# Mixer tables in blocks of four powers, double-buffered mixer inputs, and the gate moved per 512-token tile into the last passes

**Trace summary.** How to read it: one execution, slowest core, us unless ns; L and a number is a source line. 1 busy time by engine, 2 the same in 40 slices (tenths; PEclk the granted TensorE clock), 3 DMA queues, 4 the chain that set the end, 5 groups by cost and what they waited for, 6 DMA issues and landing times.

```text
span 2806.3 us, 30729 instructions; the slowest of 8 cores (2786.1 to 2806.3 us)
## 1 busy us (share of the span) xinstructions
PE 2212.9 (79%) x10004; PEld 912.0 (32%) x10004; DVE 1113.3 (40%) x2598; ACT 903.7 (32%) x1626; POOL 236.4 (8%) x360
## 2 busy tenths in 40 slices
PE   5756998796886987999984586789304799999998
PEld 2323433342332332443431121222101343444443
DVE  2112245547446446424243365642342333342421
ACT  2312332333333323334233243345422232232310
POOL 1000000000000000000000615531000000000000
PEclk9978999999999988999996698899757899999999
DMA  9989755474574655544322813320235335335352
GB/s 204 209 195 225 155 155 151 122 200 102 143 179 102 178 144 138 169 146 146 94 95 71 246 26 96 87 65 16 75 67 144 104 114 174 114 129 163 111 164 85
DMA packets 123595, 371.89 MB, mean 133 GB/s; under 512 B 26032, under 2 KB 43568, under 8 KB 120624
## 3 DMA queue, kind: packets, MB, share of 16 engines
q1 hardware_dynamic: 100144, 282.10, 33.3%
q0 software_dynamic: 23296, 87.83, 15.7%
HBM read 345.13 MB, written 86.62 MB: 154 GB/s over the span
## 4 chain that ended last, share of the span: by engine, by line
PE 49%; DVE 18%; DMA 15%; ACT 6%; issue 5%; SPq 5%; POOL 1%; DVEq 1%; ACTq 0%; POOLq 0%
PE ps L369 12%; PE ps L350 10%; PE ps L356 9%; DMA wguB<-wgu 3%; DMA wgu<-i_ffn_wgu 3%; DMA ycat<-ysD 2%; PE ps L1781 2%; DMA wdB<-wd 2%; PE ps L1372 2%; PE ps L1348 2%; DMA mixc<-i_mixc 1%; DVE hs L908 1%; DVE act L392 1%; DVE yn L1687 1%; SPq L1276 1%
## 5 line engine op out<-in xcount | busy, mean ns | idle before, releaser
L350 PE MATMUL ps<-hbf,wgu 128*128 128x512 bf16 x1408 | 361.6, 403 | 134.4 <-DVE act L392 93.8
L369 PE MATMUL ps<-act,wd 128*128 128x512 bf16 (+1 forms) x1408 | 331.1, 388 | 24.9 <-DMA wd<-i_ffn_wd 24.9
L356 PE MATMUL ps<-hbf,wgu 128*128 128x512 bf16 x1344 | 323.9, 385 | 0.0
L392 DVE TENSOR_TENSOR act<-ps,sil 128x512 bf16<-128x512 f32 (+1 forms) x176 | 121.3, 689 | 381.3 <-PE ps L356 224.6
L350 PEld LDWEIGHTS ps<-hbf,wgu 128*128 128x128 bf16 x1408 | 139.5, 102 | 327.0 <-issue 196.3
L1463 ACT ACTIVATE PT<-ps 128x1024 bf16<-128x1024 f32 (+3 forms) x160 | 143.1, 895 | 271.0 <-PE ps L1351 270.9
L369 PEld LDWEIGHTS ps<-act,wd 128*128 128x128 bf16 (+1 forms) x1408 | 138.6, 100 | 216.3 <-issue 72.4
L356 PEld LDWEIGHTS ps<-hbf,wgu 128*128 128x128 bf16 x1344 | 133.9, 100 | 166.8 <-issue 14.5
L350 PE MATMUL ps<-hbf_d,wgu_d 128*128 128x512 bf16 x704 | 172.3, 389 | 14.8 <-DVE hbf_d L1908 14.8
L380 ACT ACTIVATE sil<-ps 128x512 f32<-128x512 f32 (+1 forms) x176 | 104.2, 592 | 204.0 <-PE ps L350 189.1
L369 PE MATMUL ps<-act_d,wd_d 128*128 128x512 bf16 x704 | 160.1, 380 | 0.0
(11 more groups left out here) (304 smaller groups left out, 2769.7 us busy)
## 6 DMA issues: line engine op xcount, KB each, us to landing
wgu<-wguB SPq DMA_DIRECT2D x147, 512.0 KB, 4.5
wgu_d<-wguB SPq DMA_DIRECT2D x84, 512.0 KB, 3.8
wd<-wdB SPq DMA_DIRECT2D x56, 704.0 KB, 5.1
wd_d<-wdB SPq DMA_DIRECT2D x32, 704.0 KB, 4.2
xs<-i_xT SPq DMA_DIRECT2D x8, 2048.0 KB, 13.2
wgu<-i_ffn_wgu POOLq DMA_DIRECT2D x21, 512.0 KB, 18.6
wguB<-wgu SPq DMA_DIRECT2D x21, 512.0 KB, 17.0
wguB<-i_ffn_wgu POOLq DMA_DIRECT2D x21, 512.0 KB, 8.6
```

The costliest lines, as they stand in the source:

```text
L350: i = e.matmul(pg, lhsT=wt[:, k, 0:128], rhs=F["hbf"][:, k, :], start=k == 0, stop=k == 7)
L356: i = e.matmul(pu, lhsT=wt[:, k, 128:256], rhs=F["hbf"][:, k, :], start=k == 0, stop=k == 7)
L369: i = e.matmul(P[d % 4], lhsT=F["wd"][0:fs, s, f, :], rhs=F["act"][0:fs, f, :], start=f == 0, stop=f == NF - 1)
L392: e.tensor_tensor(out=F["act"][0:fs, f, :], in0=up, in1=F["sil"][0:fs, f % 2, :], op=ALU.mult).then_inc(*DVs.up("act", p, f))
```

**Starting point.**

- time, median of three runs: 2816.37 us (2811.95 to 3000.11)
- the profiled execution: 2807.91 us, its slowest core's span 2806.3 us
- spans of the eight cores: 2786.1 to 2806.3 us
- busy: PE, DVE, ACT, POOL: 79%, 40%, 32%, 8%
- stages in the profiled core: first layer to 1544 us, attention to 1987 us, gate to 2088 us, second layer to the end

**Reference program.**

```python
x = x + 0.5 * swiglu(rms_norm(x, ffn1_norm), w_gate, w_up, w_down)
c_q_in, c_kv_in, k_r, u = split(rms_norm(x, mix_norm) @ w_in)
y_mla = mla_mixer(c_q_in, c_kv_in, k_r, positions, ...)   # causal attention, 4 heads
# s5 branch: a complex diagonal recurrence per group of 16 channels
x_t = a * x_{t-1} + bbar @ u_t          # a = exp((a_re + i a_im) * dt), 64 states, 32 groups
y_t = Re(c @ x_t) + d * u_t
g = gelu(y);  y_ssm = g * sigmoid(g @ w_glu + b_glu)
x = x + concat(rms_norm(y_mla), rms_norm(y_ssm)) @ w_o
x = x + memory_cross_attention(rms_norm(x, xattn_norm), mem, ...)
x = x + 0.5 * swiglu(rms_norm(x, ffn2_norm), ...)
```

**Modification.** It has three parts.

1. **Tables.** Powers are made four at a time. `AP_` holds the factor's first, second and fourth power; a block of four powers (`V4`, 256 columns) is the last block times the fourth power. Slots 10 to 13 make the input side, 14 the output matrix, 15 to 18 the output side, and `t_rot` goes from slot 11 to slot 19.
2. **Mixer inputs.** `U` gets two buffers. `load_first` loads `L1T` and `U` (now 16 DMAs) of group c nine blocks after group c-1 began; `load_second` loads `TZ` and `CA` when the last `y` of c-1 has run. `yD` changes its layout so that a tile of 512 tokens is contiguous per channel, and its stores move from POOL to SP, behind `load_second`, as 64 DMAs of 16 KB per group (`store_y`) in place of 16 of 64 KB. POOL's `turns` no longer stand behind them.
3. **Gate.** The gate stage is gone. Tile 0's gate stands at the head of the prologue, the gate of tile m+1 in slots 0, 1, 2 and 4 of pass 8+m. `yn` is written straight into `ycat`, and `ysD` is gone. `wo` moves from slots 3 to 10 to slots 6 to 13, `xasum` from 13 to 15, `hbx` from 14 and 15 into 16, `xq` from 17 to 20 to 18 to 21. `hbx` shares its tile with `hs`, `yg` with `xqf`, `gb` with `qx`, `gsq` with `xsq`; SP loads `yg` of tile 1 behind slot 1 of pass 8 and of tiles 2 and 3 near the ends of passes 8 and 9 (`load_y`).

```diff
 def table_sides(c):
...
-    for f in range(12, 20):
-        out[f] = [("t_pow", c, 2 * f - 24), ("t_pow", c, 2 * f - 23)]
...
+           16: [("t_pow", c, "o", 1)], 17: [("t_pow", c, "o", 2)], 18: [("t_pow", c, "o", 3)], 19: [("t_fir", c), ("t_rot", c)], 20: [("t_strip", c)]}
...
             elif kind == "t_pow":
...
+                s, b = it[2], it[3]
+                w.wait_ge(*w.at("v4", c, s, b))
+                if s == "i":
+                    e.copy(out=L1b[:, 4 * b:4 * b + 4, :, :].rearrange("p k z s -> p z k s"), in_=V4[b % 2][:, :, :, :]).then_inc(*ACs.up("l1", c, b))
+                else:
+                    for z, sc in ((0, 1.0), (1, -1.0)):
+                        e.activation(out=CAb[:, z, :, 4 * b:4 * b + 4, :].rearrange("p q k h -> p k q h"),
+                                     in_=V4[b % 2][:, z, :, :].rearrange("p k (q h) -> p k q h", h=16), func=AF.Copy, scale=sc
+                                     ).then_inc(*ACs.up("ca", c, b))
...
+    def times_dve(e, w, o, v, a, n, *key):
+        ar, ai = [a[:, z, :].rearrange("p (o s) -> p o s", o=1).to_broadcast([128, n, 64]) for z in range(2)]
+        t = [vt[:, z, 0:n, :] for z in range(2)]
         w.wait_ge(*DVs.last())
+        e.tensor_tensor(out=o[0], in0=v[0], in1=ar, op=ALU.mult).then_inc(*DVs.up())
+        e.tensor_tensor(out=o[1], in0=v[1], in1=ar, op=ALU.mult).then_inc(*DVs.up())
+        e.tensor_tensor(out=t[0], in0=v[1], in1=ai, op=ALU.mult).then_inc(*DVs.up())
+        e.tensor_tensor(out=t[1], in0=v[0], in1=ai, op=ALU.mult).then_inc(*DVs.up())
         w.wait_ge(*DVs.last())
+        e.tensor_tensor(out=o[0], in0=o[0], in1=t[0], op=ALU.subtract).then_inc(*DVs.up())
+        e.tensor_tensor(out=o[1], in0=o[1], in1=t[1], op=ALU.add).then_inc(*DVs.up(*key))
...
+                    what = "l1" if s == "i" else "ca"
+                    if b >= 2:
+                        w.wait_ge(*w.at(what, c, b - 2))
+                    elif s == "o":
+                        w.wait_ge(*w.at("l1", c, 3))
+                    times_dve(e, w, v(b % 2, 0, 4), v((b + 1) % 2, 0, 4), AP_[2], 4, "v4", c, s, b)
...
 def pre_d(m):
...
+    gu = {0: [("gelu", m)], 1: [("glu", m, 0), ("glu", m, 1)], 2: [("glu", m, 2), ("glu", m, 3)], 4: [("gsum", m), ("yn", m)]}
+    for d in range(8):
+        gu[6 + d] = [("wo", m, d)]
...
-            if n + 2 in CB[1:]:
-                load_mixer(e, w, CB.index(n + 2))
+            for c in range(4):
+                if c and n == CB[c - 1] + 9:
+                    load_first(e, w, c)
+                if c and n == CB[c] - 4:
+                    load_second(e, w, c)
+                    store_y(e, w, c - 1)
+                if 2 <= c and n == CB[c - 2] + 12:
+                    load_un(e, w, c)
+        store_y(e, w, 3)
...
-    def load_mixer(e, w, c):
+    def store_y(e, w, c):
+        w.wait_ge(*w.at("y", c, 7, "free"))
+        for m in range(4):
+            for k in range(8):
+                for t in range(2):
+                    e.dma_start(out=yD[c, :, :, m, t, k, :].rearrange("g h j -> h g j"),
+                                in_=yev[16 * k:16 * k + 16, :, t, 32 * m:32 * m + 32]).then_inc(*dma["y_out"].up("y_st", c))
+    def load_first(e, w, c):
+        if c:
+            w.wait_ge(*w.at("z", c - 1, 3, "p"))
+        e.dma_start(out=L1T[:, :, :, :], in_=L1D[c].rearrange("t k h g x -> (k h) t g x")).then_inc(*dma["l1_in"].up("L1T", c))
+        w.wait_ge(*w.at("ud_st", c))
+        if c >= 2:
+            w.wait_ge(*w.at("y", c - 2, 7, "p"))
+        for k in range(L):
+            p = 15 - k
+            e.dma_start(out=U[16 * (p % 8):16 * (p % 8) + 16, c % 2, p // 8, :, :], in_=udD[c, k // 8, k % 8, :, :, :]
+                        ).then_inc(*dma["ud_in%d" % (c % 2)].up("U", c))
+    def load_second(e, w, c):
         if c:
             w.wait_ge(*w.at("y", c - 1, 7, "p"))
         for k in range(L):
...
-        w.wait_ge(*w.at("ud_st", c))
-        e.dma_start(out=U[:, :, :, :], in_=udD[c].rearrange("t k h g j -> (k h) t g j")).then_inc(*dma["ud_in"].up("U", c))
-        if c < 3:
-            load_un(e, w, c + 1)
+        e.dma_start(out=CA[:, :, :, :].rearrange("p z q x -> p (z q x)"), in_=CAD[:, c, :]).then_inc(*dma["ca_in"].up("CA", c))
...
+        rearrange_u(e, w, 0)
+        turns(e, w, 0)
+        rearrange_u(e, w, 1)
         for c in range(4):
-            if c == 0:
-                rearrange_u(e, w, 0)
-            turns(e, w, c)
             if c < 3:
-                rearrange_u(e, w, c + 1)
...
+                turns(e, w, c + 1)
+            if c + 2 < 4:
+                rearrange_u(e, w, c + 2)
...
+                if f == 1 and m == 0:
+                    load_y(e, w, 1)
                 if f == 1 and m < 3:
                     load_m(e, w, m + 1)
...
+                if d == 6 and m < 2:
+                    load_y(e, w, m + 2)
...
+    def load_y(e, w, m):
+        if m:
+            w.wait_ge(*w.at("qx", m - 1, 3))
+        for c in range(4):
+            e.dma_start(out=yg[:, c, :], in_=yD[c, :, :, m, :, :, :].rearrange("g h t k j -> (g h) (t k j)")).then_inc(*dma["yg_in"].up("yg", m))
...
+            elif kind == "yn":
+                kk = ("gsum", m)
+                w.wait_ge(*w.at(*kk, "r"))
+                if m:
+                    w.wait_ge(*w.at("wo", m - 1, 7, "p"))
+                for d in range(4):
+                    o = ycat[:, 4 + d, :].rearrange("p (j k) -> p k j", k=L)
+                    e.scalar_tensor_tensor(out=o, in0=yg[:, d, :].rearrange("p (k j) -> p k j", k=L), scalar=hglu[:, 4 + d:5 + d],
+                                           in1=rx[:, rx_slot(kk)[0], :].rearrange("p (k j) -> p k j", k=L), op0=ALU.mult, op1=ALU.mult
+                                           ).then_inc(*DVs.up("yn", m))
```

More of the change, by code:

```diff
@@ L202, in order_d @@
     gu, dn = pre_d(0)
-    out = [("ldm", 0)]
+    out = []
     for f in range(NF):
@@ L1322, in turns @@
             e.tensor_tensor(out=row(sinT), in0=far(0), in1=near(3), op=ALU.mult).then_inc(*POs.up())
-            e.tensor_tensor(out=row(rtmp), in0=far(2), in1=near(1), op=ALU.mult).then_inc(*POs.up())
+            e.tensor_tensor(out=row(rtmp), in0=far(1), in1=near(2), op=ALU.mult).then_inc(*POs.up())
             w.wait_ge(*POs.last())
@@ L1773, in d_pe @@
                 ffn_pe(e, w, it)
+            elif kind == "glu":
+                d = it[2]
+                b = bank_pe(w, it)
+                w.wait_ge(*w.at("gb", m))
+                w.wait_ge(*w.at("w_glu"))
+                for k in range(4):
+                    i = e.matmul(b, lhsT=w_glu[:, k, d * 128:(d + 1) * 128], rhs=gb[:, k, :], start=k == 0, stop=k == 3)
+                i.then_inc(*PEs.up(*it, "p"))
+            elif kind == "gsum":
+                b = bank_pe(w, it)
+                w.wait_ge(*w.at("gsq", m, 3))
+                for k in range(4):
+                    i = e.matmul(b, lhsT=ones_bf[:, :], rhs=gsq[:, k, :], start=k == 0, stop=k == 3)
+                i.then_inc(*PEs.up(*it, "ss"))
             elif kind == "wo":
@@ L1838, in d_act @@
                 ffn_act(e, w, it)
+            elif kind == "gelu":
+                w.wait_ge(*w.at("yg", m))
+                for c in range(4):
+                    e.activation(out=yg[:, c, :], in_=yg[:, c, :], func=AF.Gelu_apprx_tanh).then_inc(*ACs.up("gelu", m, c))
+            elif kind == "glu":
+                d = it[2]
+                w.wait_ge(*w.at(*it, "p"))
+                if d >= 2:
+                    w.wait_ge(*w.at("gm", m, d - 2))
+                elif m:
+                    w.wait_ge(*w.at("gm", m - 1, d + 2))
+                e.activation(out=gth[:, d % 2, :], in_=bank(it), func=AF.Tanh, bias=hglu[:, d:d + 1], scale=0.5).then_inc(*ACs.up(*it, "free"))
+                w.wait_ge(*w.at("gm", m, d))
+                if m:
+                    w.wait_ge(*w.at("xqn", m - 1, 3, "ss"))
+                e.activation(out=gsq[:, d, :], in_=yg[:, d, :], func=AF.Square, scale=0.5).then_inc(*ACs.up("gsq", m, d))
+            elif kind == "gsum":
+                w.wait_ge(*w.at(*it, "ss"))
+                rsqrt_act(e, w, it, bank(it), rx_write(w, it), 512)
             elif kind in ("wo", "xo"):
@@ L1886, in d_dve @@
             x = F["xs"][m % 2]
-            if kind in ("wo", "xo"):
+            if kind == "gelu":
+                if m:
+                    w.wait_ge(*w.at("xs", m - 1, 3, 1, "p"))
+                for c in range(4):
+                    w.wait_ge(*w.at("gelu", m, c))
+                    e.tensor_copy(out=gb[:, c, :], in_=yg[:, c, :]).then_inc(*DVs.up("gb", m))
+            elif kind == "glu":
+                d = it[2]
+                w.wait_ge(*w.at(*it, "free"))
+                w.wait_ge(*w.at("gb", m))
+                e.scalar_tensor_tensor(out=yg[:, d, :], in0=gth[:, d % 2, :], scalar=1.0, in1=yg[:, d, :], op0=ALU.add, op1=ALU.mult
+                                       ).then_inc(*DVs.up("gm", m, d))
+            elif kind == "yn":
```

(7 more changed lines are left out.)

291 lines of the change are left out of this document (93 added, 198 removed).

**Effect.** Faster: a run takes 2.7% less time than it did.

The changed kernel takes 2740.08 us (median; 2731.29 to 2922.98), the kernel before 2814.89 in the same runs: a ratio of 0.973, 95% interval 0.970 to 0.976. The forecast was 2742 us.

The account below looks back on a forecast made before the run. PE bounds the second layer's passes; a chain of loads, ACT and DVE bounds the gate stage and prologue. Tables -16, mixer +5, before the passes -95, in them +36: -70 us, forecast 2742 us, range 2685 to 2790.

Parts of the forecast that it names:

- The turn of the loop: Table slots: `act` waits for `sil`, `sil` for the copy, the copy for DVE's block, that for the previous `act`; 5.0 us.
- the rival that the tables are hidden: First-layer table passes: PE's run-ahead lets copies finish before `sil` is due; -60 instead of -16, 2698 us; chance 0.17.
- +34 us for the stores: Attention: DVE's first evacuation waits 11 to 17 us per group for the previous group's `yD` stores; PE loses +34.
- The later landing of the second query tile: Attention: issued behind group 0's 16 `U` loads, the tile lands 0 to 11 us later; PE already waits, +6.
- the 27.5 us of waiting for `U`: Attention: PE's wait for `U` in three groups goes, since `load_first` stands nine blocks into the group before.
- The 7.5 us for POOL's copy of `ud`: Attention, groups 1 and 2: the copy ran beside DVE's `z` and moves; its length counted once as saved.
- the stretch came out: Attention, first score to SP's load of `yg`: forecast +5 us, with -15 and +25 as the ends.
- The rival of slower stores: SP's queue in the attention: 128-byte pieces take 0.95 us per store instead of 0.57; +80, 2822 us; chance 0.10.
- the landing of `yg`: Tile 0's gate at the prologue's head: its 1 MB of `yD` lands in 8 us, between 6.5 and 20.
- its rival for tile 0: Prologue: `yD` lands only after 4 MB of casting loads, `wo` starts 35 us later; 2777 us; chance 0.10.
- its bound of -80: Attention's end to first `gu` of pass 8: -80 instead of -95 if `yD` comes only after 20 to 30 us.
- the first stretch: Start to the first score, holding the table passes: forecast -16 us, 4 us less per pass in four.

**Why the prediction was right, point by point.**

**Tables: right in mechanism and size.** -16 forecast, -20.5 between the traces, -17.8 with nothing else changed. The turn of the loop, summed from five rows, came to 5.0 us and measures 5.02; in it the pair of copies takes 0.63 us, not 0.9, and the hand-offs that the sum left out make up for it. That the loop, and not the work, holds the slots is shown by the copies put a `sil` later; the rival that the tables are hidden needed that edit, and even with it DVE's long slots remain.

**Mixer: the mechanism right, the stores mis-sized.** The term was +34 us for the stores; it measures 14.4. I took issue and landing from `L1D`: 0.57 us and 5 us. The stores take 31.07/64 = 0.49 us each and land 1.7 us after issue. `TZ` ahead of them takes 7.5 to 10.2 us where 10.1 was taken. So from the last `y` of a group to the last landing it is 45.0, 41.7 and 47.7 us instead of 51 to 55, and DVE's three waits are shorter by about as much. The later landing of the second query tile was put at +6 and measures +2.9.

Of what was to go, the 27.5 us of waiting for `U` went. The 7.5 us for POOL's copy of `ud` did not: the copy now holds a mask where it held a `z`. A row of POOL and of DVE, first before, then after:

```profile
1796.01 7.54 POOL L1301 COPY ud<-un 128x4096 bf16<-128x4096 bf16 x1
...
1797.05 6.79 DVE L1548 TENSOR_TENSOR z<-z 128x256 f32<-128x256 f32 x1
```

```profile
1723.93 7.53 POOL L1348 COPY ud<-un 128x4096 bf16<-128x4096 bf16 x1 [3.30 <-DMA un<-uD]
...
1724.83 6.72 DVE L1567 TENSOR_SCALAR PT<-PT,consts 128x256 bf16<-128x256 bf16 x1 [1.42 <-ACT PT L1511]
```

The `z` that begins beside the copy ends 0.3 us behind it and takes 6.79 us, where those of this kind that stand free take 0.48 on average. Each of the four copies holds one such instruction: before, three masks (6.57, 4.17 and 6.84 us) and this `z`, after the change four masks (7.04, 3.76, 4.09 and 6.72). PE's waits for `z` fall from 8.3 to 7.1 us, those for the masks only from 39.7 to 39.4. So the stretch came out 12.7 us better than forecast, where the stores and the query tile alone would give 22.7.

The rival of slower stores is refuted by the 0.49 us, as it needed 0.9. *DMA: Bandwidth & Descriptors* of the Trainium skill (Specifications) puts a read-modify-write below 512 bytes. No price of that kind shows here: these pieces have 128 bytes, and the stores land in 1.7 us, those of the kernel before, four times as large and with pieces of 512 bytes, in 4.5:

```profile
yD<-yev POOLq DMA_DIRECT2D x64, 64.0 KB, 4.5
```

**Tile 0: the step that missed.** "I take 8" us for the landing of `yg`, with 6.5 to 20 as bounds, was wrong: 25.8. The bound came from a load that had only `w_glu` beside it. In the changed kernel 4.7 MB of casting loads start 0.6 us after it, and the DMAs are busy 97% or more from 1962 us until all is in. Holding three of them back brings `wo` to 41.6 us after the load and the stretch to 121.3, so this accounts for the 14 us. The prediction had named both the place and the size: its rival for tile 0, at 0.10, is `yD` starved by the casting loads, though for 35 us, and its bound of -80 is for a load that takes 20 to 30 us; -80.9 came. The rest of the chain was right: 28.5 us for the gate (28), 80.2 from `wo` to the first `gu` (79.6).

**Passes: each wait where it was put.** `wo` waits 5.0 us for `yn` in all three (5), the gate of pass 8 12.1 us for its late load (13). Passes 9 and 10 cost 10.2 and 8.0 us more where about 8 was forecast; pass 8 24.5 where the parts give 21. Pass 11, which has no gate, is 2 us longer: its work is 1 us shorter, and from the last store of the output to the end it is 14.4 us instead of 11.4. I know no cause for that.

The table loads of ACT beside the passes cost PE nothing that shows: its list of waits from pass 8 on has no row for `act_d`. *ScalarE: Activation LUTs* of the Trainium skill (What ACT_TABLE_LOAD costs) has a drain of about 1.4 us with each. ACT's timeline in pass 9 shows neither gap nor drain on either side of one, and the 77 loads of the trace have at most 0.02 us in front of the next activation:

```profile
2277.88 0.60 ACT L377 ACTIVATE sil_d<-ps 128x512 f32<-128x512 f32 x1
2278.50 1.28 ACT L1813 ACT_TABLE_LOAD   x1
2279.79 2.19 ACT L1813 ACTIVATE xqf<-xqf 128x512 f32<-128x512 f32 x4
2282.00 1.28 ACT L377 ACT_TABLE_LOAD   x1
```

The total fits to 2 us by luck, because the misses cancel: against the forecast the first stretch came out 7 us better (5.5 of it the other core), the attention 13 better, the prologue 14 worse and the passes 9.

**What to carry to other kernels.**

Where engines run lists in order, follow a new dependence around all the lists before adding up work: a copy that stands ahead of the `sil` which the copied block's engine needs makes a loop, and its turn is the period of the slot, however little each engine has to do. When a stage is taken out, the loads that stood behind it start with the ones that are urgent now, so price those with the new neighbours. And a side task moved to where its engine is idle is paid by whoever is next in that engine's list.

**What was not expected of the hardware.**

A store of 16 KB in 128 pieces of 128 bytes issues in 0.49 us on SP and lands after 1.7 us, while one of 32 KB in pieces of 256 bytes took 0.57 and 5.3: at these sizes the issue of a DMA is the price, not its bytes. (The landings are not quite alike: the DMAs were 32% busy in 1677 to 1709 us, while the first ran, and 74% in 524 to 540 us of the trace before, while the second did.) On the profiled cores of the two traces, each DVE instruction on SBUF tiles alone that began beside POOL's copy of `ud` took 3.8 to 7.0 us and ended 0.1 to 0.3 us behind the copy, while those that read PSUM ran beside it in their usual 0.42 to 0.69. And 1 MB of `yg`, issued ahead of everything else on SP's queue, took 25.8 us while POOL's casting loads ran, and under 12 with three of them held back.
